# Loading, squaring, scaling and rounding the gate weights beside the scan instead of beside the second values

## What was changed

The gate weights get a buffer of their own, five rows of 512 float32 for each partition, in which the raw rows stand one row behind the rounded ones (`slack` is 1; the output weights keep 2). They are loaded behind piece 7. Their squares are taken in two halves behind those of the early output weights, the sum over partitions stands between `outputs(2)` and `scores(0)` on TensorE, and the scale and the low parts stand on VectorE between the last quarter of the scan and the first `add_bias`. With a slack of 1, the high part of row k waits for the low part of row k-1. `project(14)` waits for the scale, since the sum lies in its accumulator. The load of the last norm's gain now has the wait for the fourth `outputs`.

```diff
@@ -1018,15 +1018,15 @@
         c.link(nc.vector.tensor_scalar(t[4], t[2], 2.0 ** -14, None, MUL))
         nc.vector.reciprocal(t[3], t[4]).then_inc(done, 1)
 
-    def square_weights(self, act, weights, rows, col, loaded):
-
-        raw, _, _, energy, _ = weights
+    def square_weights(self, act, weights, rows, col, loaded, squared):
+
+        raw, _, _, energy, _, slack = weights
         act.wait_ge(loaded, 16)
         if col > 0:
-            act.wait_ge(self.w_squared, col + 1)
+            act.wait_ge(self.w_squared, squared)
         n = (rows.stop - rows.start) * raw.shape[2] // 2
-        unused = raw[:, 0:2, :].rearrange("p k m -> p (k m)")[:, 0:n].bitcast(BF16)
-        self.nc.scalar.activation(unused, raw[:, rows.start + 2:rows.stop + 2, :].rearrange("p k m -> p (k m)"), ACT.Square,
+        unused = raw[:, 0:slack, :].rearrange("p k m -> p (k m)")[:, 0:n].bitcast(BF16)
+        self.nc.scalar.activation(unused, raw[:, rows.start + slack:rows.stop + slack, :].rearrange("p k m -> p (k m)"), ACT.Square,
                                   accum_out=energy[:, col:col + 1]).then_inc(self.w_squared, 1)
 
     def spread_weights(self, pe, weights, cols, squared, ps):
@@ -1049,19 +1049,19 @@
 
     def weights_hi(self, act, weights, nth, k, before):
 
-        raw, hi, _, _, top = weights
+        raw, hi, _, _, top, slack = weights
         act.wait_ge(self.w_scale_ready, nth + 1)
-        if k >= 2:
-            act.wait_ge(self.w_lo_ready, before + k - 1)
-        self.nc.scalar.activation(hi[:, k, :], raw[:, k + 2, :], ACT.Identity, scale=top[:, 3:4]).then_inc(self.w_hi_ready, 1)
+        if k >= slack:
+            act.wait_ge(self.w_lo_ready, before + k - slack + 1)
+        self.nc.scalar.activation(hi[:, k, :], raw[:, k + slack, :], ACT.Identity, scale=top[:, 3:4]).then_inc(self.w_hi_ready, 1)
 
     def weights_lo(self, v, weights, nth, k, before):
-        raw, hi, lo, _, top = weights
+        raw, hi, lo, _, top, slack = weights
         v.wait_ge(self.w_scale_ready, nth + 1)
         v.wait_ge(self.w_hi_ready, before + k + 1)
-        if k >= 2:
-            v.wait_ge(self.w_lo_ready, before + k - 1)
-        self.nc.vector.scalar_tensor_tensor(out=lo[:, k, :], in0=raw[:, k + 2, :], scalar=top[:, 3:4], in1=hi[:, k, :],
+        if k >= slack:
+            v.wait_ge(self.w_lo_ready, before + k - slack + 1)
+        self.nc.vector.scalar_tensor_tensor(out=lo[:, k, :], in0=raw[:, k + slack, :], scalar=top[:, 3:4], in1=hi[:, k, :],
                                             op0=MUL, op1=SUB).then_inc(self.w_lo_ready, 1)
 
 
@@ -1129,7 +1129,7 @@
 
 
             after_ca = ca[:, :, :, :].rearrange("p g l h -> p (g l h)")
-            glu_parts = after_ca[:, 0:6 * D_SSM].rearrange("p (k m) -> p k m", m=D_SSM)
+            glu_parts = sb("glu_parts", [P, 5, D_SSM])
             fg = after_ca[:, 6 * D_SSM:6 * D_SSM + D]
             two_rows = lambda x: x[:, :, :].rearrange("p g k -> p (g k)")[:, 0:2 * D].rearrange("p (a m) -> p a m", a=2)
             x_in, res = two_rows(cos), two_rows(sin)
@@ -1142,9 +1142,9 @@
             halves = lambda parts, m: (parts.bitcast(F16)[:, :, 0:m], parts.bitcast(F16)[:, :, m:])
             glu_hi, glu_lo = halves(glu_parts, D_SSM)
             w_hi, w_lo = halves(w_out_parts, D)
-            g_energy, g_top, w_energy, w_top = sb("g_energy", [P, 1]), sb("g_top", [P, 6]), sb("w_energy", [P, 3]), sb("w_top", [P, 6])
-            glu_weights = (glu_parts, glu_hi, glu_lo, g_energy, g_top)
-            out_weights = (w_out_parts, w_hi, w_lo, w_energy, w_top)
+            g_energy, g_top, w_energy, w_top = sb("g_energy", [P, 2]), sb("g_top", [P, 6]), sb("w_energy", [P, 3]), sb("w_top", [P, 6])
+            glu_weights = (glu_parts, glu_hi, glu_lo, g_energy, g_top, 1)
+            out_weights = (w_out_parts, w_hi, w_lo, w_energy, w_top, 2)
             early_rows = 2 * SLOT // D - 2
             self.w_all_ready, self.w_scale_ready, self.w_hi_ready, self.w_lo_ready = self.sem(
                 ctx, "w_all_ready", "w_scale_ready", "w_hi_ready", "w_lo_ready")
@@ -1219,6 +1219,7 @@
                         tz_loaded, 16)
                 sp.wait_ge(proj_done, last_use(4) + 1)
                 self.load_piece(sp, 7)
+                sp.dma_start(glu_parts[:, 1:, :], i["glu_w"]).then_inc(glu_loaded, 16)
                 sp.dma_start(mask[:, :], i["mask"]).then_inc(mask_loaded, 16)
 
                 def load_y(q):
@@ -1239,11 +1240,10 @@
                         load_y(q - 1)
                     if q == 2:
                         load_y(2)
-                        sp.wait_ge(y_done, 4)
-                        sp.dma_start(glu_parts[:, 2:, :], i["glu_w"]).then_inc(glu_loaded, 16)
                 load_y(3)
                 sp.wait_ge(proj_done, len(uses))
                 sp.dma_start(w_out_parts[:, 2 + early_rows:, :], i["w_out"][:, early_rows:]).then_inc(w_out_loaded, 16)
+                sp.wait_ge(y_done, 4)
                 sp.dma_start(fg, i["final_norm_g"].partition_broadcast(P)).then_inc(fg_loaded, 16)
                 sp.wait_ge(spread, 4)
                 for t in range(2):
@@ -1448,10 +1448,13 @@
                 turn(5)
                 turn(6)
                 outputs(2)
+                pe.wait_ge(moved, 13)
+                self.spread_weights(pe, glu_weights, 2, 3, glu_top_ps)
                 scores(0)
                 project(13)
                 turn(7)
                 scores(1)
+                pe.wait_ge(self.w_scale_ready, 1)
                 project(14, lambda: scores(2))
                 scores(3)
                 outputs(3)
@@ -1464,7 +1467,6 @@
                 nc.tensor.matmul(bound_ps, self.cst[:, ONES:ONES + P], self.lone[:, :, :].rearrange("p n x -> p (n x)"),
                                  start=True, stop=True).then_inc(all_ready, 1)
                 pe.wait_ge(last_gate, 1)
-                self.spread_weights(pe, glu_weights, 1, 2, glu_top_ps)
                 pe.wait_ge(biased, PAIRS)
                 values(2)
                 turn_weights(3)
@@ -1477,7 +1479,7 @@
                 pe.wait_ge(scale_ready, 1)
                 gate_unit(1)
                 pe.wait_ge(gated, 2)
-                self.spread_weights(pe, out_weights, 3, 4, out_top_ps)
+                self.spread_weights(pe, out_weights, 3, 5, out_top_ps)
                 for mo in range(2, 4):
                     gate_unit(mo)
                 project_out()
@@ -1561,8 +1563,12 @@
                 move_drive(3)
                 move_y(1)
                 self.piece_hi(act, 7)
-                self.square_weights(act, out_weights, slice(0, early_rows), 0, w_out_early)
+                self.square_weights(act, out_weights, slice(0, early_rows), 0, w_out_early, 0)
+                self.square_weights(act, glu_weights, slice(0, 2), 0, glu_loaded, 0)
+                self.square_weights(act, glu_weights, slice(2, 4), 1, glu_loaded, 2)
                 move_y(2)
+                for k in range(4):
+                    self.weights_hi(act, glu_weights, 0, k, 0)
                 move(13)
                 exponent(0)
                 exponent(1)
@@ -1580,7 +1586,6 @@
 
                 for c in range(3):
                     gelu(c)
-                self.square_weights(act, glu_weights, slice(0, 4), 0, glu_loaded)
 
                 def y_half(c):
                     act.wait_ge(y_scale_ready, 1)
@@ -1610,13 +1615,10 @@
                 y_half(0)
                 y_half(1)
                 gelu(3)
-                self.weights_hi(act, glu_weights, 0, 0, 0)
-                self.weights_hi(act, glu_weights, 0, 1, 0)
                 for c in range(2, 4):
                     y_half(c)
-                    self.weights_hi(act, glu_weights, 0, c, 0)
-                self.square_weights(act, out_weights, slice(early_rows, early_rows + 3), 1, w_out_loaded)
-                self.square_weights(act, out_weights, slice(early_rows + 3, KT), 2, w_out_loaded)
+                self.square_weights(act, out_weights, slice(early_rows, early_rows + 3), 1, w_out_loaded, 3)
+                self.square_weights(act, out_weights, slice(early_rows + 3, KT), 2, w_out_loaded, 4)
                 sigmoid(0)
                 sigmoid(1)
                 attn_half(0)
@@ -1833,6 +1835,9 @@
                 ts(half_unscale, self.top[:, 7, 4:5], 0.5, None, MUL, ALU.bypass)
                 self.piece_lo(v, 7)
                 scan_quarter(6)
+                self.scale_weights(v, c, glu_weights, 0, glu_top_ps)
+                for k in range(4):
+                    self.weights_lo(v, glu_weights, 0, k, 0)
                 v.wait_ge(bias_in, 16 * 8)
                 v.wait_ge(mask_loaded, 16)
                 add_bias(0)
@@ -1869,7 +1874,6 @@
                 c.link(nc.vector.tensor_copy(y_top[:, 1:2], bounds[:, 1:2]))
                 self.power_and_scale(c, [y_top[:, x:x + 1] for x in range(5)], y_scale_ready)
                 move_weights(2)
-                self.scale_weights(v, c, glu_weights, 0, glu_top_ps)
```

(1 more changed line is left out.)

## What the kernel has to compute

```python
z = _rmsnorm(h, norm_g) @ w_in
u, g_ssm, q, k, v, g_attn = jnp.split(z, SPLITS, axis=-1)
# _s5_branch(u, ...)
_, _, s_re, s_im = lax.associative_scan(_ssm_combine, (a_re, a_im, bu_re, bu_im), axis=1)
y = einsum('blgp,ghp->blgh', s_re, c_re) - einsum('blgp,ghp->blgh', s_im, c_im)
y = jax.nn.gelu(y.reshape(bsz, seq, D_SSM) + d_skip * uf)
y = y * jax.nn.sigmoid(y @ glu_w + glu_b)          # the gate unit
# layer
y_ssm = _s5_branch(...) * jax.nn.silu(g_ssm)
y_attn = _swa_branch(q, k, v, attn_sinks, rel_bias) * jax.nn.silu(g_attn)
h = h + jnp.concatenate([y_ssm, y_attn], axis=-1) @ w_out
return _rmsnorm(h, final_norm_g)
```

## Where the time went without the edit

| | before |
|---|---|
| median of 3 runs | 479.71 us (477.35 to 480.49) |
| the profiled execution's own time | 479.87 us |
| its span on the slowest core, core 2 | 478.1 us |
| spans of the 8 cores | 468.2 to 478.1 us |
| TensorE busy | 425.6 us (89%) |
| VectorE busy | 361.5 us (76%) |
| ScalarE busy | 236.4 us (49%) |
| mean granted TensorE clock, core 2 | 0.95 |
| granted clock in 363 to 374 us, 374 to 384 us, 384 to 394 us | 0.50, 0.74, 1.00 |
| granted clock in 404 to 414 us, 414 to 424 us | 0.80, 0.86 |
| DMA in 404 to 424 us | 224 GB/s |

### Profiler output for the unedited kernel

How to read it: one execution, slowest core, us unless ns; L and a number is a source line. 1 busy time by engine, 2 the same in 40 slices (tenths; PEclk the granted TensorE clock), 3 DMA queues, 4 the chain that set the end, 5 groups by cost and what they waited for, 6 DMA issues and landing times. The chain is left out here.

```text
span 478.1 us, 5956 instructions; the slowest of 8 cores (468.2 to 478.1 us)
## 1 busy us (share of the span) xinstructions
PE 425.6 (89%) x2112; PEld 294.3 (62%) x2112; DVE 361.5 (76%) x573; ACT 236.4 (49%) x412; POOL 155.1 (32%) x161
## 2 busy tenths in 40 slices
PE   2989799999899999889869998489998997689994
PEld 1768477778788878767734474366576666334441
DVE  2823988899746789895987999789676869889542
ACT  4546756558665642423343350636132389697221
POOL 0002413421333344267648996370000014040000
PEclk9999979999999999999998999599996699799998
DMA  8897645392967332022022963008252303920061
GB/s 220 256 324 182 209 177 197 116 333 101 294 243 228 144 105 89 1 74 103 1 88 74 123 149 110 1 8 82 78 153 46 67 1 110 282 92 2 10 190 64
DMA packets 29573, 61.28 MB, mean 128 GB/s; under 512 B 14728, under 2 KB 16552, under 8 KB 28136
## 3 DMA queue, kind: packets, MB, share of 16 engines
q1 hardware_dynamic: 29544, 60.90, 44.4%
HBM read 55.12 MB, written 4.59 MB: 125 GB/s over the span
## 5 line engine op out<-in xcount | busy, mean ns | idle before, releaser
L923 PE MATMUL all_acc<-past_w_hi,past_x_hi 128*128 128x512 f32 x176 | 73.9, 420 | 13.3 <-DVE past_w_lo L776 9.4
L580 DVE TENSOR_TENSOR past_x_lo<-all_weights,past_x_hi 128x1024 fp32r<-128x1024 f32 x32 | 41.0, 1283 | 47.2 <-ACT past_x_hi L445 47.0
L285 PE MATMUL all_acc<-all_weights 128*128 128x512 f16 x312 | 72.5, 391 | 0.0
L923 PE MATMUL all_acc<-past_w_hi,past_x_lo 128*128 128x512 f32 x176 | 70.4, 400 | 0.0
L923 PE MATMUL all_acc<-past_w_lo,past_x_hi 128*128 128x512 f32 x176 | 70.3, 400 | 0.0
L445 ACT CAST past_x_hi<-all_weights 128x1024 fp32r<-128x1024 f32 x32 | 33.4, 1044 | 59.8 <-PE all_acc L923 28.0
L285 PEld LDWEIGHTS all_acc<-all_weights 128*128 128x128 f16 x312 | 30.9, 102 | 37.4 <-issue 5.1
L248 ACT ACTIVATE all_weights<-all_weights,all_gain_scaled 128x256 f16<-128x256 f32 x48 | 22.4, 502 | 54.7 <-DVE all_top L236 34.1
L923 PEld LDWEIGHTS all_acc<-past_w_hi,past_x_hi 128*128 128x128 f32 x176 | 34.2, 194 | 21.9 <-DVE past_x_lo L580 11.9
L256 DVE SCALAR_TENSOR_TENSOR all_weights<-all_weights,all_gain_scaled 128x256 f16<-128x256 f32 x56 | 39.8, 751 | 7.5 <-ACT all_weights L248 7.2
L923 PEld LDWEIGHTS all_acc<-past_w_hi,past_x_lo 128*128 128x128 f32 x176 | 34.1, 194 | 7.7
(11 more groups left out here) (329 smaller groups left out, 871.6 us busy)
## 6 DMA issues: line engine op xcount, KB each, us to landing
all_weights<-in_x_t SPq DMA_DIRECT2D x32, 512.0 KB, 5.8
all_weights<-in_x_tok SPq DMA_DIRECT2D x32, 512.0 KB, 5.2
all_weights<-in_w SPq DMA_DIRECT2D x7, 1024.0 KB, 7.0
all_weights<-in_w_out SPq DMA_DIRECT2D x1, 2560.0 KB, 13.4
past_u<-in_w SPq DMA_DIRECT2D x4, 512.0 KB, 8.7
own_cos<-in_x_tok SPq DMA_DIRECT2D x4, 512.0 KB, 10.5
out<-own_sin SPq DMA_DIRECT2D x8, 256.0 KB, 2.0
all_weights<-in_w_out SPq DMA_DIRECT2D x1, 1536.0 KB, 6.2
```

What stands on the lines that cost most here:

```text
L285: last = nc.tensor.matmul(out, w[:, k, c0:c0 + P], x[:, k, :], start=m == 0, stop=m == last_step)
L580: nc.vector.tensor_tensor(x_lo[:, t % 3], raw[t % 3], x_hi[:, t % 3], SUB).then_inc(lo_ready, 1)
L923: last = nc.tensor.matmul(acc[t % 3], x[:, t % 3, k, :], w[:, k, :], start=m == 0, stop=m == len(steps) - 1)
```

## Timing with the edit

Slower: a run takes 1.2% more time than it did.

The changed kernel takes 485.45 us (median of 4 runs, 484.46 to 486.62), against 479.04 us before (4 runs). The ratio is 1.0124, with a 95% interval of 1.0085 to 1.0164: slower by 1.2%, and about 5 us above the forecast. In some executions the cores of one die ran at a lower granted clock whatever the kernel; the ratios here leave those executions out, while a median of 6 or 10 runs can hold them.

What follows compares the result with a forecast made beforehand. TensorE was taken as the bound until the fourth outputs (about 398 us), then the second output weights' load, its squares and TensorE's sum. 479.7 + 3.4 - 1.1 - 1.5 = 480.5 us, range 475.5 to 485.5 us.

Steps and rivals of the forecast that it cites:

- The sum can't start before 376.7, so scores(0) come 3.4 us later: Ahead of the first scores: squares of early output weights, then gate weights, delay TensorE's sum; scores start near 377.0, not 373.60.
- If the clock comes back when it did, 1.1 us are regained: Behind the first scores: the stall falls into half clock, so an unchanged clock return gives back 1.1 us.
- One megabyte less beside the late load is worth 1.5 us: At the second output weights' load: gate weights no longer share the DMA engines, worth about 1.5 us by estimate.
- VectorE's added 6.8 us mostly fill its wait: On VectorE before add_bias(0): the added 6.8 us mostly fill its wait for scores(1).
- Late, the third gate unit waits for the output weights' sum, so the earlier gate units gain little: At the gate units: the first come about 2 us earlier, but the third needs the late-loaded output weights' sum of squares.
- the likeliest case (within 1%): Whole kernel: a time within 1% of the kernel before, given chance 0.62.
- The forecast's own slow case, at 486 us: Around the first scores: the stall prolongs the half clock by some 10 us, for about 486 us; slower by over 1%: 0.23.

## Afterwards

### Why the prediction was right and where it missed

The main cause of the measured slowdown (479.04 to 485.45 us) is a stall of TensorE ahead of the first attention scores, scores(0): its new sum waits for the gate weights' squares, which ScalarE takes only behind the high parts of the last piece of the input weights (piece 7) and 2.75 us of other squares. With it, scores(0) come 24.16 us after the start of the last drive quarter (the matmuls that make the scan's inputs) on every core, against 16.6 to 20.1 us before. With the squares ahead of piece 7 and the weights' high and low parts back at their old places, the kernel took 477.97 us, a ratio to before of 0.9992 (0.9962 to 1.0022), against 1.0124 for the change as it was made. With the parts put back and the squares left where they made TensorE wait, it took 483.82 us, so the stall accounts for 5.9 us between these two.

- "The sum can't start before 376.7, so scores(0) come 3.4 us later": the mechanism was right, and the size held for a core at half clock. The sum started at 375.99 on the slowest core, behind a wait of 3.06 us, and the distance to scores(0) grew by 4.0 us (the forecast let the sum itself cost 0.3 us and it took 0.9). It was off for the others. The forecast read one core of the profile before, which had a granted clock of 0.50 in 363 to 378 us; three of the eight had 1.00 from 368 us on and had scores(0) 3.3 to 3.5 us sooner. The squares on ScalarE, with the high and low parts of piece 7 ahead of them, now set the start, so a full clock on TensorE gained nothing any more, and those three lost 7.4 us. The mean loss up to scores(0) is 5.3 us instead of 3.4. This is the first term that was mis-sized.
- "If the clock comes back when it did, 1.1 us are regained": it didn't come back then. Before, the clock of the slowest core rose in 378 to 380 us (0.69), and in 380 to 384 it was 1.00; after, it rose in 380 to 384 (0.72), some 3 us later, and the 24 matmuls of the projection behind the first scores, which themselves start 3.3 us later, took 6.46 us instead of 6.63: 0.2 us regained. The three cores that had been at full clock lost another 1.7 to 2.2 us between scores(0) and scores(3), since behind the stall they too were at 0.50. The Trainium skill (TensorE: Matmul & The Clock Gate, "What's actually happening") has the clock set by how busy the engine has recently been, at 2.4 GHz or at 1.2. The trace agrees only in part: cores that had 0.94 to 1.00 ahead of the stall had 0.50 behind it, but before the change TensorE was busy in all of 368 to 378 us on the slowest core, and the clock stayed at 0.50. The three stretches of before, on its slowest core, and then the three of the changed kernel on its slowest core:

```profile
368.00:374.00 6.00, 6.00 (x29) 5.88 (x29) 5.36 (x12) 5.47 (x8) 0.00 (x0) 0.50 0.00 1
374.00:378.00 4.00, 4.00 (x20) 2.95 (x20) 3.83 (x6) 0.77 (x3) 0.00 (x0) 0.50 0.31 41
378.00:380.00 2.00, 2.00 (x8) 0.78 (x7) 1.93 (x3) 0.00 (x0) 0.00 (x0) 0.69 0.61 88
```

```profile
374.00:377.00 3.00, 1.01 (x5) 1.03 (x5) 2.63 (x4) 2.22 (x5) 0.00 (x0) 0.50 0.00 0
377.00:380.00 3.00, 3.00 (x17) 2.78 (x18) 1.54 (x6) 1.02 (x2) 0.00 (x0) 0.50 0.50 66
380.00:384.00 4.00, 4.00 (x14) 1.59 (x15) 1.50 (x2) 1.76 (x3) 0.00 (x0) 0.72 0.61 147
```

  The columns are: from and to, length, busy time of TensorE, its weight loads, VectorE, ScalarE and GpSimd, granted clock, DMA share, GB/s.
- "One megabyte less beside the late load is worth 1.5 us": not borne out. The forecast put this term in without a row to work it out from. With only the buffer and the early load changed, the load took 13.6 to 14.1 us from its issue on the three cores that waited for it, against 13.4 to 14.5 us on the three such cores of before, so no gain is seen; but it took anything from 9.0 to 14.3 us on the cores of the changed kernel, and a difference of 1.5 us can't be read from so few. About 1 us came from elsewhere: y's last store and load were through sooner, and the issue moved up with them. Alone, the buffer and the early load were worth 0.4% (476.87 us, ratio 0.9964, 0.9933 to 0.9995).
- "VectorE's added 6.8 us mostly fill its wait": right as the kernel stood, and it hid a second bound. From the scale to the last low part it is 7.8 us, of which 4.0 are waits for ScalarE's high parts. `add_bias(0)`, VectorE's step behind scores(0), moved from 24.05 to 32.1 us behind the drive quarter, and scores(1), already late, didn't wait for it. With the high and low parts put back alone, the kernel took 483.82 us: the stall sufficed. With the squares moved ahead alone, it took 485.2 us at its quickest: TensorE then waited up to 7.85 us for `add_bias(0)` instead. Two bounds of like height lay over each other; taking either away showed little, and taking both gave the whole loss back.
- "Late, the third gate unit waits for the output weights' sum, so the earlier gate units gain little": right. The stretch from the first gate unit to the output projection got 1.1 us shorter on the mean core (13.92 to 12.84), while the first gate unit itself came no sooner behind scores(3) (23.36 to 23.44). On the slowest core of the changed kernel this stretch took 17.38 us, 3.7 more than on the slowest of before: TensorE idled 2.66 us ahead of the sum, and the last two gate units took 7.99 us instead of 5.34. One core of before (core 6) had 17.07 us in it too. How much this adds to the median isn't settled: a run that put ScalarE's first sigmoid and TensorE's third gate unit ahead of the late squares and their sum took 485.75 us and made a wait of its own, with this stretch at 13.5 to 15.3 us.

The sum was 480.5 us and the kernel took 485.45, which lies in the stated range by 0.05 us: that much is luck. The side and the place of the loss were right, the likeliest case (within 1%) was not. The forecast's own slow case, at 486 us, came closer in its number only: it let the stall prolong the half clock by some 10 us, and on the slowest core it was some 3.

### What to carry to other kernels

Work moved into an engine's idle time is only free if its consumer's place in another engine's list comes after it is done. Ask at which place of its list each engine will want the moved result, and what the producer has ahead of it. Where several cores ran at different clocks, read the distance between the same two instructions on all of them, since a chain of the other engines takes away what a full clock gave. When one of two suspected causes is removed and nothing happens, remove both before acquitting either.

### What the runs showed of the hardware

- The distance from the last drive quarter to the first scores took few values. In the kernel before it was 20.13 to 20.14 us on the five cores with a granted clock of 0.50 in 368 to 374 us, and 16.6 to 16.8 us on the three with 1.00. With only the gate weights' buffer and early load changed it was 20.12 us on one core and 16.7 to 16.8 us on seven. With the stall it was 24.04 to 24.18 us, in 24 cores of three kernels. Which of them a core gets goes with its clock, and executions differ in how many cores are slow there.
- Behind the stall of 3.1 to 6.7 us, all eight cores of the changed kernel had a granted clock of 0.50 in 374 to 378 us, four of them (0, 2, 3 and 7) with 0.94 to 1.00 in 363 to 368 us, ahead of it. Where TensorE waited only 1.00 us at the second scores, the clock stayed at 1.00.
- The second load of the output weights took 9.0 to 14.3 us from its issue to its first user on the eight cores of one execution of the changed kernel, with no load of the gate weights beside it.
- A wait of 2.66 us on TensorE was followed by matmuls at a granted clock of 0.50 (24 matmuls in 7.99 us, against 5.34, so 2.7 us more), and a wait of 7.85 us likewise (sixteen in 3.10 us, against 1.71, and twelve in 4.77 us, against 2.76, so 3.4 us more). The row is of the first, with its columns as above:

```profile
428.00:432.00 4.00, 4.00 (x11) 1.47 (x12) 3.00 (x7) 1.68 (x2) 2.81 (x2) 0.50 0.00 0
```
